# Order and gates of the first loads in a decoder layer: weight blocks, third tile, memory tokens

## What was changed

Block 1 waits for the second part of tile 0 (before: the third), block 2 for the third, block 3 for the fourth, block 4 for block 0. Tile 2 waits for block 3, the memory tokens wait for block 4 and the second part of tile 2. The planner's model of transfers in the first 330 us has new constants (start at 5.0, 320 GB/s, 1.0 us after the last byte, a latency of 1.0 or 2.5 us ahead), and the cost of one kind of attention matmul follows the tile's width. The engines' fixed orders are planned anew with this.

```diff
--- before.py
+++ after.py
@@ -91,7 +91,7 @@
         self.fin = {}
         self.done = {}
         self.count = {}
-        self.dma_free = 6.0
+        self.dma_free = 5.0
         self.dma_of = {"sp": 0.0, "pool": 0.0}
         self.table = None
         self.streams = []
@@ -102,8 +102,8 @@
             self.free[j.eng] = t + (0.55 if j.eng == "pool" else 0.06)
             t = self.free[j.eng]
             if t < 330.0:
-                self.dma_free = max(self.dma_free, t) + j.size / 290e3
-                fin = self.dma_free + 2.0 + j.lag
+                self.dma_free = max(self.dma_free, t + (2.5 if j.eng == "pool" else 1.0)) + j.size / 320e3
+                fin = self.dma_free + 1.0 + j.lag
             else:
                 self.dma_of[j.eng] = max(self.dma_of[j.eng], t) + j.size / 300e3
                 fin = self.dma_of[j.eng] + 2.2
@@ -480,9 +480,9 @@
         return Job("sp", "x", (t, i), 0, after, slot=n, sem="d_h%d_%d" % (self.slot_of[t], i), inc=16, size=4096 * self.wid[t] // n)
 
     def s_x(self):
-        yield from self.P.until(("d_wgu", 0, 1))
+        yield from self.P.until(("d_wgu", 0, 3))
         for i in range(2):
-            yield self.x_load(2, i, [("d_wgu", 0, 0)])
+            yield self.x_load(2, i, [("d_wgu", 0, 3)])
         yield from self.P.until(*self.mem_end())
         for t in (3, 4) if self.late else (3, 4, 5):
             for i in range(2):
@@ -528,6 +528,10 @@
 
 
 
+    def first_gate(self, f):
+
+        return ("x", 0, f) if f < 4 else ("d_wgu", 0, 0)
+
     def s_wgu(self):
         first = True
         for si, (which, tiles, j, _) in enumerate(self.steps):
@@ -537,7 +541,7 @@
                     continue
                 sl, freed = yield from self.wgu_slots.get()
                 self.wgu_at[si, f] = sl
-                yield Job("pool", "d_wgu", (si, f), 0, [("x", 0, 1 + f)] if si == 0 and f < 3 else (), slot=sl, freed=freed, sem="d_wgu%d" % sl, inc=16, size=1 << 20)
+                yield Job("pool", "d_wgu", (si, f), 0, [self.first_gate(f)] if si == 0 and f < 5 else (), slot=sl, freed=freed, sem="d_wgu%d" % sl, inc=16, size=1 << 20)
 
     def s_wd(self):
         for si, (which, tiles, j, _) in enumerate(self.steps):
@@ -662,7 +666,7 @@
     def s_memory(self):
         P = self.P
         yield from P.until(*[("up", 0, 2, f) for f in range(5)])
-        yield Job("sp", "d_mem", (), 0, (), inc=16, size=1 << 20)
+        yield Job("sp", "d_mem", (), 0, [("d_wgu", 0, 4), ("x", 2, 1)], inc=16, size=1 << 20)
         yield from self.norm(("mem",), 8, [("d_mem",)] * 8, ())
         for cg in range(8):
             yield Job("pool", "d_wm", (cg,), 0, (), slot=cg % 2, freed=[("mkv", cg - 2, 1)] if cg > 1 else (), sem="d_wm%d" % (cg % 2),
@@ -923,7 +927,7 @@
         for e in range(2):
             yield from self.P.until(("acc", t, p, nk - 1, e))
             b, bf = yield from self.banks.get(self.k["tail"])
-            yield Job("pe", "as", (t, p, e), 1.25, [("acc", t, p, nk - 1, e)], bank=b, freed=bf)
+            yield Job("pe", "as", (t, p, e), 0.87 * self.wq[t] / 512, [("acc", t, p, nk - 1, e)], bank=b, freed=bf)
             yield Job("act", "al", (t, p, e), 0.60, [("as", t, p, e)], bank=b, table="ln")
             self.banks.put(b, ("al", t, p, e))
             yield Job("act", "ar", (t, p, e), 0.60, [("al", t, p, e)], table="ln")
@@ -1560,8 +1564,8 @@
                 w.wait_ge(*D[n])
             if kind == "d_wgu":
                 si, f = k
-                if si == 0 and f < 3:
-                    w.wait_ge(*D["x", 0, 1 + f])
+                if si == 0 and f < 5:
+                    w.wait_ge(*D[self.first_gate(f)])
                 e.dma_start(out=self.WGU[j.slot], in_=dr["wgu"][self.steps[si][0]][f]).then_inc(S[j.sem], 16)
             elif kind == "d_wd":
                 si, m = k
@@ -1610,7 +1614,7 @@
             if kind == "x":
                 t, i = k
                 if t == 2:
-                    w.wait_ge(*D["d_wgu", 0, 0])
+                    w.wait_ge(*D["d_wgu", 0, 3])
                 elif t in (3, 4) or not self.late:
                     for n in self.mem_end():
                         w.wait_ge(*D[n])
@@ -1619,6 +1623,8 @@
                         w.wait_ge(*D["app", "mix", t - 5, c])
                 self.load_x(e, S, t, i, j.slot)
             elif kind == "d_mem":
+                w.wait_ge(*D["d_wgu", 0, 4])
+                w.wait_ge(*D["x", 2, 1])
                 e.dma_start(out=self.MEMF, in_=dr["memT"]).then_inc(S["d_mem"], 16)
             elif kind == "s_win":
                 i, = k
```

## The computation

```python
h = h + 0.5 * swiglu(rmsnorm(h, ffn1_norm), ffn1_w_gate, ffn1_w_up, ffn1_w_down)
z = rmsnorm(h, mix_norm) @ w_in                  # c_q 256 | c_kv 128 | k_rope 64 | z_pool 512
a = mla_group(...)                               # 4 heads, causal, low-rank q and kv
p = pool_group(...)                              # windows 2, 4, 8, 16
h = h + concatenate([a, p]) @ w_out
h = h + memory_cross_attention(rmsnorm(h, xattn_norm), rmsnorm(mem, mem_norm), w_mq, w_mkv, w_mo)
h = h + 0.5 * swiglu(rmsnorm(h, ffn2_norm), ffn2_w_gate, ffn2_w_up, ffn2_w_down)
out = rmsnorm(h, final_norm)
```

## Where the time went without the edit

| | before |
|---|---|
| time, median of 3 runs | 1798.11 us (1797.15 to 1799.3) |
| profiled execution, span of the slowest core (core 3) | 1794.7 us |
| TensorE busy in it | 1737.1 us (97%) |
| spans of the eight cores | 1778.9 to 1794.7 us |
| median of the cores 0 to 3, and 4 to 7 | 1786.4 and 1784.3 us |
| PE idle before L1031, released by arena<-wgu, whole run | 4.2 us |
| PE idle before its sum matmuls (L1022), released by ScalarE, whole run | 21.6 us, 14.1 of it up to the first |
| GB/s of the core, 20 to 25 and 45 to 60 us | 247 and 45 |

### One profiled run, no edit

How to read it: one execution, slowest core, us unless ns; L and a number is a source line. 1 busy time by engine, 2 the same in 40 slices (tenths; PEclk the granted TensorE clock), 3 DMA queues, 4 the chain that set the end, 5 groups by cost and what they waited for, 6 DMA issues and landing times.

```text
span 1794.7 us, 27546 instructions; the slowest of 8 cores (1778.9 to 1794.7 us)
## 1 busy us (share of the span) xinstructions
PE 1737.1 (97%) x8266; PEld 777.7 (43%) x8266; DVE 987.2 (55%) x1608; ACT 766.4 (43%) x1371; POOL 196.5 (11%) x375
## 2 busy tenths in 40 slices
PE   5999999999999999999999999999999999999997
PEld 1444544444444444444444444444443344344443
DVE  3473644245644242655677654678768875454445
ACT  4523232143452101462565533457655754433434
POOL 1021211000101010100000000110010001022220
PEclk9999999999999999999999999999999999999999
DMA  9288987634554232334422354654453327698983
GB/s 232 46 158 173 167 179 149 163 51 101 104 155 67 49 58 47 50 64 84 91 43 41 62 112 106 97 88 91 91 80 74 65 63 156 174 150 151 156 134 113
DMA packets 99526, 189.97 MB, mean 106 GB/s; under 512 B 26160, under 2 KB 52144, under 8 KB 98224
## 3 DMA queue, kind: packets, MB, share of 16 engines
q0 software_dynamic: 53424, 117.40, 41.3%
q1 hardware_dynamic: 45952, 70.72, 12.9%
HBM read 286.72 MB, written 18.74 MB: 170 GB/s over the span
## 4 chain that ended last, share of the span: by engine, by line
PE 86%; DMA 8%; DVE 2%; issue 2%; ACT 1%; POOL 0%; DVEq 0%; SPq 0%; ACTq 0%; POOLq 0%
PE ps L1031 41%; PE ps L1041 21%; PE ps L1135 6%; PE ps L1145 4%; PE ps L1090 3%; PE ps L1165 2%; PE ps L1022 2%; PE ps L1173 2%; PE ps L1187 2%; DMA arena<-wgu 2%; DMA arena<-x 1%; DMA arena<-w_mkv 1%; DMA arena<-w_in 1%; DVE arena L1369 1%; DMA wo_s<-arena 1%
## 5 line engine op out<-in xcount | busy, mean ns | idle before, releaser
L1031 PE MATMUL ps<-arena 128*128 128x512 bf16 (+1 forms) x3872 | 867.1, 379 | 6.7 <-DMA arena<-wgu 4.2
L1031 PEld LDWEIGHTS ps<-arena 128*128 128x128 bf16 x3872 | 379.1, 98 | 459.7 <-issue 16.5
L1041 PE MATMUL ps<-arena 128*128 128x512 bf16 (+1 forms) x1936 | 435.8, 378 | 3.7 <-DMA arena<-wda 2.1
L1393 DVE SCALAR_TENSOR_TENSOR arena<-ps,arena 128x512 f32<-128x512 f32 (+1 forms) x352 | 240.3, 687 | 183.8 <-PE ps L1041 182.4
L1385 DVE TENSOR_TENSOR arena<-ps,arena 128x512 bf16<-128x512 f32 (+1 forms) x242 | 166.2, 687 | 250.5 <-PE ps L1031 214.3
L1041 PEld LDWEIGHTS ps<-arena 128*128 128x128 bf16 x1936 | 189.0, 98 | 228.9 <-issue 8.9
L1318 ACT ACTIVATE arena<-ps 128x512 bf16<-128x512 f32 (+2 forms) x336 | 166.1, 572 | 106.7 <-PE ps L1135 102.7
L1374 DVE TENSOR_TENSOR arena<-ps,arena 128x512 f32<-128x512 f32 (+1 forms) x130 | 88.9, 684 | 178.8 <-ACT arena L1247 178.6
L1225 ACT ACTIVATE arena<-arena 128x512 bf16<-128x512 f32 (+2 forms) x208 | 119.6, 610 | 156.7 <-PE ps L1022 114.2
L1251 ACT ACTIVATE arena<-ps 128x512 bf16<-128x512 f32 x112 | 66.7, 596 | 276.9 <-PE ps L1031 276.8
L1525 DVE TENSOR_TENSOR arena<-arena 128x512 f32<-128x512 f32 (+4 forms) x312 | 184.7, 645 | 0.2 <-DVE arena L1525 0.2
(11 more groups left out here) (99 smaller groups left out, 873.2 us busy)
## 6 DMA issues: line engine op xcount, KB each, us to landing
arena<-wgu POOLq DMA_DIRECT2D x132, 512.0 KB, 5.6
arena<-wdb POOLq DMA_DIRECT2D x96, 192.0 KB, 4.1
arena<-wda POOLq DMA_DIRECT2D x96, 160.0 KB, 3.8
arena<-win_s SPq DMA_DIRECT2D x34, 256.0 KB, 4.4
arena<-x SPq DMA_DIRECT2D x16, 512.0 KB, 7.4
arena<-x SPq DMA_DIRECT2D x8, 1024.0 KB, 15.4
arena<-wo_s SPq DMA_DIRECT2D x24, 256.0 KB, 2.9
arena<-xk_s SPq DMA_DIRECT2D x24, 256.0 KB, 3.3
```

Source lines behind the costliest of these rows:

```text
L1031: ins = e.matmul(ps[:, b, 0:self.fw(which, t)], lhsT=wt[:, 0 if kind == "gate" else 1, kc, :], rhs=xn[:, kc, :], start=kc == 0, stop=kc == 7)
L1041: ins = e.matmul(ps[:, b, 0:N], lhsT=wt[:, (f - f0) * 128:(f - f0 + 1) * 128], rhs=self.product(si, f, t), start=f == f0, stop=f == f1 - 1)
L1393: e.scalar_tensor_tensor(out=h, in0=ps[:, b, 0:self.fw(which, t)], scalar=0.5, in1=h, op0=ALU.mult, op1=ALU.add).then_inc(S["dadd"], 1)
```

## On the chip

About level: a run takes 0.49% less time than it did.

The changed kernel took 1790.26 us (median of 4 runs, 1789.13 to 1793.47) against 1798.7 us for the kernel before beside it: ratio 0.9951, interval 0.9933 to 0.9969. Beside the kernel before on another chip it took 1791.2 against 1797.8 us: ratio 0.9966, interval 0.9953 to 0.9979. In some executions the cores of one die run at a lower granted clock and the time is some per cent longer; every median, ratio and mean span in this document leaves those executions out.

The account below looks back on a forecast made before the run. TensorE, busy 97% of the span, bounds the kernel, but loads bound it at the change. Terms 4.2 + 1.7 - 1 = 4.9 us, about 4.6 allowing for cores whose clock didn't fall, gave 1793.5 us, range 1788 to 1800.

Parts of the forecast that it names:

- the forecast wanted it near 58: Tile 2 is needed only behind ten units, near 58 us; landing near 45 us leaves room for its norm.
- The failed step: In the first step's start: 4.2 us of waits plus 1.7 us of clock less 1 us, 4.9 us gained.
- 4.2 us of waits for blocks: TensorE's waits ahead of the third, fourth and fifth weight block, 2.39, 0.57 and 1.26 us, all should go.
- 1.7 us of lost clock: After the first wait the clock is at 0.66, a unit takes 5.30 against 3.62 us; it should not fall.
- The transfers: Moving 3 MB out of blocks two to five's way lands the fifth before about 36 us, tile 2 near 45.
- The cost on the other side: Second block, started earlier, shares engines with tile 0's last two parts, which the first norm awaits: up to 1 us.
- The clock: With all three waits for blocks gone at the start, the clock should not fall: 1.7 us gained.
- The rival: New planner constants reorder all engines, the 5.2 us w_mkv wait about doubles, tile 2's norm late: 1803 us; slower 0.13.

## Afterwards

### Why the prediction was right or wrong

The time, 1790.3 us, lay in the forecast range of 1788 to 1800, and faster was the likeliest outcome named. The mechanism behind it was mostly wrong, so that the time came out near the forecast of 1793.5 was luck.

**What made the kernel faster.** The main cause is the new order of the engines, and in it the place of tile 2's first norm. The change's new constants make the planner believe that tile 2 lands 6 us earlier, so VectorE scales it ahead of some products of tile 1. Before, the first unit of tile 2 waited for the scaling chunk by chunk: TensorE did 72 matmuls from 60 to 80 us on core 3, after the change 94, worth 4.8 us at 0.216 us each (3.9 us on average over the odd cores, which hold the slowest core of nearly every run of the kernel before). With the new order and the old gates the kernel took 0.9975 of the time before (0.9964 to 0.9987). With the kernel before and tile 2 merely believed to land 3 us earlier, which on the odd cores moves nothing but tile 2's norm (17 of 1642 TensorE jobs), it took 0.9974 (0.9964 to 0.9985), 1790.8 against 1795.0 us, and the same 94 matmuls stood in the stretch. The odd cores' mean span fell by 6.0 us with that one norm moved, and by 4.7 with the whole new order, which has 153 more of these jobs elsewhere and costs the even cores 2.7 us.

The rows of the kernel before held this: tile 2 had landed by 38 us, and the forecast wanted it near 58, as ten units of 3.5 us behind a start at 23.3 would give. With the waits and the sums between them its first unit really started near 69.4 us (an estimate: 24 matmuls of 0.216 us behind 64.22, where the last row ahead of the waits begins), and its norm was late even so.

**The failed step: the sum of 4.2 us of waits for blocks, plus 1.7 us of lost clock, less 1 us.** These 4.9 us took what the gates remove for what they are worth. With the new gates alone, every order kept, the kernel took 1796.8 against 1796.1 us, 1.0002 of the kernel before (0.9988 to 1.0017). The waits for blocks were gone, as foretold; the gain was not there. On core 3 the first unit started 1.0 us later, a new wait of 1.05 us stood before the sums of tile 1, and the clock fell elsewhere, so that 80 matmuls took 19.0 us and not the 17.4 of full clock. In the profiled executions the odd cores' waits up to 100 us fell by 1.8 us only, from 23.1 to 21.3, and those from 100 to 455 us rose by 1.7, from 5.0 to 6.7. The lead of 2.6 us that they had at the first down matmuls, near 50 us, was gone at 448 us. Why it goes is not shown: those later waits vary between executions of any of these kernels from 2.3 to 6.7 us.

**The transfers.** The fifth block was expected before about 36 us; the last two blocks were asked for from 17.4 to 18.4 us and the longest landing of a block was 18.2 us, so it was there by about 36.6. Tile 2 was expected near 45 us and was complete at 46.8, when the memory tokens were asked for. That reading of the DMA rows was good. But the early block met no early unit: the unit that was to start from 40 us on instead of at 45.88 started near 47 us (an estimate: 56 matmuls of 0.216 us behind 34.97), as the first unit came so late.

**The cost on the other side, "up to 1 us".** It was looked for in the wrong tile. Tile 0's last parts landed as before (ScalarE's squares of them begin at 15.92 against 15.95 us on core 3). It was the second half of tile 1 that came late, at 29.2 instead of 25.5 us; block 1, which was asked for at 13.84 instead of 16.42 us, shares the DMA engines with it. With the gates alone that half came at 27.9 us, so much of the delay comes with the gates and without the order. The new order moreover puts a sum of that half ahead of the first unit, which so starts at 30.4 and not 23.3 us. On core 3 the start was thus 7.1 us late, where the term allowed 1 us; how much of that reaches the end is told below. The waits for blocks shrink by a late start alone: with the old gates and the new order they were 1.7 us on core 3, not 4.2. The Trainium skill, "DMA: Bandwidth & Descriptors", section "Queues, rings and completion order", states that each DMA engine goes round between the queues that have work. This trace agrees: with block 1 asked for 2.6 us earlier, the tile's half that was already under way landed 3.8 us later, while the DMA engines were as full as before (share 1.01 before, 1.03 after, from 20 to 30 us).

**What the late start costs in the end.** With tile 1's sums put behind the first units, the first unit began at 24.1 us, but beside the changed kernel it took 1792.0 against 1791.2 us (0.9964 and 0.9966 of the kernel before): nothing that shows in the slowest core, though the odd cores' mean span was 2.4 us shorter and the even cores' 3.4. On the profiled executions of that pair a lead of 4.4 us at 91 us was gone at 442 us, with 3.8 us more of waits in between, most of it for w_mkv. The forecast hadn't asked what follows a gain at 45 us: a stretch with loads of its own, in which an earlier start can turn into a longer wait.

**The clock.** The forecast had it not fall once the waits were gone. In the changed kernel it was granted at 1.00 from 35 to 40 us, where it had been 0.66. With the gates alone it fell all the same, to 0.94 and 0.89 in the stretches from 30 to 50 us, behind a start with other waits, and 80 matmuls took 19.01 us, against 17.43 in the changed kernel.

**The rival.** The strongest way to the other side was that the new constants of the planner reorder all engines and cost time at the weights of the memory tokens and at tile 2's norm. It named the right part with the wrong sign: reordering was the gain, and tile 2's norm was its place. The wait for w_mkv, which was to double from 5.2 us, was 2.7 us on core 3; over the odd cores it hardly changed (3.5 us before, 3.7 after).

**What stays open.** Whether the gates pay on the new order. With tile 2's norm moved forward and nothing else, they did: 1787.3 against 1790.8 us on one chip, and the odd cores' mean span 3.4 us shorter. On the new order, the nearest pair on one chip shows nothing: 1790.9 us with the gates and the old attention cost, 1790.8 without the gates. With tile 1's sums put later as well, the new gates and the new order took 1786.4 us on that chip. The whole change took 0.9951, 0.9966 and, in two runs, 0.998 of the kernel before on three chips, the new order without the gates 0.9975 on one. That the late sums of tile 1 eat the gates' worth there fits the mean spans (with these sums later the odd cores end 2.4 us sooner), but is not shown in the time. The kernel before with tile 2's norm moved and the new gates did as well as the change or better.

### What to carry to other kernels

A wait that a gate removes is worth something only if nothing else holds the engine up next: before adding up waits, ask which load or norm the engine meets next, and try the gates with the order frozen. In a kernel whose order comes from a planner, a changed constant is a change of the program; compare the orders first, and give the order and the edit a run each. Look for a unit that is split into single matmuls with short waits between them: a norm scheduled a few jobs too late shows as little (2.35 us of waits on core 3) and cost 4.8 us there. And where the time is that of the slowest of eight cores, compare the mean spans too: moving that norm shortened the odd cores by 6.0 us, of which the time showed 4.2, as an even core then ended last in most runs.

### What the runs showed of the hardware

The first unit behind the 5.35 us wait in the changed kernel ran its first eight matmuls at half speed although the profile shows the full clock granted. From the chain of work that ended last, kernel after, core 3 (start us, us, what):

```profile
30.59 3.41 PE ps L1035 x8
34.01 1.13 PE ps L1026 x3
35.13 17.27 PE ps L1035 x80
```

3.41 us for eight is 0.43 us each, 17.27 for eighty is 0.216: the two levels, 1.2 and 2.4 GHz, while the granted clock of 30 to 35 us reads 1.00. VectorE had finished the scaling of tile 0 at 25.9 us, so no operand was late. The kernel before shows it too: its first unit's eight matmuls at 23.29 us took 3.36 us, with the clock granted at 1.00 from 20 to 30 us. The Trainium skill, "TensorE: Matmul & The Clock Gate", section "Seeing it yourself", warns that the clock's trace events were seen to be unreliable on trn2; this trace agrees, and here the matmuls' own durations tell the clock.

A second point is how the bytes are counted: in the stretch from 30 to 35 us the kernel before moved 252 GB/s and the kernel after 156, at the same full DMA engines (share 1.00 and 1.03), as blocks had taken the place of tile 2. The profile's page lists 512 KB for a block of 1 MB in float32, so a transfer that converts to bf16 is counted by what it writes. A rate read in a stretch of tiles can't be used as it stands for a stretch of converted weights.
